# Whole-matrix 2 MB expert transfers in 16 KB lines, in place of half matrices in 8 KB lines, in the MoE stage of a hybrid decoder trunk

## The diff under test

A matrix comes as one 2 MB transfer: eight consecutive rows of gate or up, or four of down, on a partition, one line of 16 KB. It goes to its slot when the last matmul on the slot's second half is done, and TensorE waits for its one arrival before the first matmul on it. Four of each 24 matrices (`HALVED`: 8 and 20, which lie in the slot that is split in memory, and 22 and 23, the last down matrices of four pairs) still come as two transfers, now as two column ranges of the same 16 KB lines. The token columns are gathered with a stride of eight in place of four, and VectorE writes the activation directly in the order that down wants (`act_f`), so that the transposes read it without a stride.

```diff
+HALVED = (8, 20, 22, 23)
...
+        act_f = at_("act_f", 202.75, WT, P)
...
-        def fours(half):
-            return half.rearrange("p (q j) -> p j q", j=4)
+        def eights(row):
+            return row.rearrange("p (q j) -> p j q", j=KT)
...
-        def expert_count(quad, m):
-            same = [i for i in range(6 * QUAD) if expert_slot(i) == expert_slot(m)]
+        def expert_count(quad, m, h):
+            same = [i for i in range(6 * QUAD) if expert_slot(i) == expert_slot(m) and (h == 0 or i in HALVED)]
...
-                    order = [(0, 0), (0, 1), (1, 0), (1, 1)]
-                    if first_turn and m0 == 8:
-                        order = [(0, 0), (1, 0), (0, 1), (1, 1)]
+                    order = [(h, e) for e in range(2) for h in ((0, 1) if m0 + e in HALVED else (None,))]
+                    if m0 == 22:
+                        order = [(0, 0), (0, 1), (1, 0), (1, 1)]
...
-                            elif h == 1:
-                                pass
...
-                            sp.wait_ge(half_done, quad * 48 + (2 * (last_in_slot(m) - e) + 2 * h + e + 1))
-                        rows = w.shape[1] // 2
-                        src = w[bass.ds((first + pair) * 2 + e, 1), h * rows:(h + 1) * rows, :]
-                        src = src.rearrange("a (p j) n -> p (a j n)", p=P)
-                        sp.dma_start(half_slot(m, h), src).then_inc(half_loaded[s][h], 16)
+                            last = 1 if h is None else h
+                            sp.wait_ge(half_done, quad * 48 + (2 * (last_in_slot(m) - e) + 2 * last + e + 1))
+                        src = w[bass.ds((first + pair) * 2 + e, 1)].rearrange("a (p j) n -> p (a j n)", p=P)
+                        if h is None:
+                            sp.dma_start(slot[s][:, :], src).then_inc(half_loaded[s][0], 16)
+                        else:
+                            src = src[:, h * SLOT // 2:(h + 1) * SLOT // 2]
+                            sp.dma_start(half_slot(m, h), src).then_inc(half_loaded[s][h], 16)
...
-                    act.activation(xn_hi[:, t, cols].rearrange("p (j q) -> p j q", j=4), fours(x[:, t, cols]),
+                    act.activation(xn_hi[:, t, cols].rearrange("p (j q) -> p j q", j=4),
+                                   eights(x[:, t, :])[:, 4 * half:4 * half + 4, :],
...
-                    pe.wait_ge(half_loaded[expert_slot(m)][h], expert_count(quad, m))
+                    if h == 0 or m in HALVED:
+                        pe.wait_ge(half_loaded[expert_slot(m)][h], expert_count(quad, m, h))
...
-                    cols = sig[:, k // 2 * 256:(k // 2 + 1) * 256].rearrange("p (q j) -> p j q", j=2)[:, k % 2, :]
-                    last = pe.transpose(bank[0][:, k * P:(k + 1) * P], cols, ident[:, :])
+                    last = pe.transpose(bank[0][:, k * P:(k + 1) * P], act_f[:, k, :], ident[:, :])
...
-                                             fours(x[:, t, half])[:, c % 2 * 2:c % 2 * 2 + 2, :],
+                                             eights(x[:, t, :])[:, 2 * c:2 * c + 2, :],
...
-                dve.tensor_tensor(sig[:, :], bank[1][:, :], sig[:, :], ALU.mult).then_inc(expert_act, 1)
+                if not isinstance(i, int) or i > 0:
+                    dve.wait_ge(a_done, i)
+                dve.tensor_tensor(act_f.rearrange("p j q -> p q j"), bank[1][:, :].rearrange("p (q j) -> p q j", j=WT),
+                                  sig[:, :].rearrange("p (q j) -> p q j", j=WT), ALU.mult).then_inc(expert_act, 1)
```

More of the change, by code:

```diff
@@ L451, in _ @@
             load_unit(2)
-            sp.dma_start(gain_picked.rearrange("p (h j) -> p h j", j=4),
-                         g_ffn[0].rearrange("(h p j) -> p h j", p=P, j=4)).then_inc(small_loaded, 16)
+            sp.dma_start(gain_picked, g_ffn[0].rearrange("(p j) -> p j", p=P)).then_inc(small_loaded, 16)
             sp.dma_start(wr[:, :, :], w_router.rearrange("(k p) n -> p k n", p=P)).then_inc(small_loaded, 16)
@@ L1527, in rest_of_x @@
                 cols = slice(c * SEQ, (c + 1) * SEQ)
-                half = slice(c // 2 * HALF, (c // 2 + 1) * HALF)
                 dve.wait_ge(xn_split, TT * (c // 2 + 1))
```

## What the kernel has to compute

```python
def grouped_moe(h, w_router, router_bias, w_gate, w_up, w_down):
    ...                     # two experts per token, chosen inside one group of four
    y = jnp.zeros_like(t)
    for e in range(N_EXPERTS):          # 16 experts
        a = jax.nn.silu(t @ w_gate[e]) * (t @ w_up[e])     # 1024 -> 512
        y = y + (a * combine[:, e:e + 1]) @ w_down[e]      # 512 -> 1024
    return y.reshape(B, S, D)
```

## Where the time went without the edit

| what | value |
|---|---|
| time, median of three | 544.01 us |
| profiled execution: its own time | 543.26 us |
| profiled execution: span | 541.5 us |
| TensorE busy | 501.0 us (93%) |
| VectorE, ScalarE busy | 255.5 us, 201.6 us |
| HBM read, mean rate | 147.68 MB, 275 GB/s |
| granted TensorE clock, mean | 0.992 |

### Profiler output for the unedited kernel

How to read it: one execution, slowest core, us unless ns; L and a number is a source line. 1 busy time by engine, 2 the same in 40 slices (tenths; PEclk the granted TensorE clock), 3 DMA queues, 4 the chain that set the end, 5 groups by cost and what they waited for, 6 DMA issues and landing times.

```text
span 541.5 us, 6884 instructions
## 1 busy us (share of the span) xinstructions
PE 501.0 (93%) x2721; PEld 341.3 (63%) x2721; DVE 255.5 (47%) x458; ACT 201.6 (37%) x320; POOL 114.7 (21%) x75
## 2 busy tenths in 40 slices
PE   0899999999999999999999988999999999999790
PEld 0898799888998788888888553353435343533240
DVE  2775765467456786853662551221222132213035
ACT  3775643335344667755343520121012110301012
POOL 7253434423133334333533000000000000000000
PEclk9999999999999999999999999999999999999996
DMA  8996444442144444447666959999999999999952
GB/s 311 345 385 228 156 155 156 156 156 102 56 157 156 156 155 156 156 158 243 273 244 257 373 206 362 424 420 422 421 421 420 422 420 422 420 422 421 421 208 82
DMA packets 38141, 149.24 MB, mean 276 GB/s; under 512 B 3516, under 2 KB 5976, under 8 KB 25816
## 3 DMA queue, kind: packets, MB, share of 16 engines
q1 hardware_dynamic: 37904, 148.20, 69.9%
q10 hardware_dynamic: 200, 0.54, 0.3%
HBM read 147.68 MB, written 1.05 MB: 275 GB/s over the span
## 4 chain that ended last, share of the span: by engine, by line
PE 80%; DVE 8%; DMA 6%; ACT 3%; issue 2%; ACTq 0%; DVEq 0%
PE bank L1106 18%; PE bank L1117 9%; PE bank L857 9%; PE bank L859 9%; PE bank L858 9%; DMA slot<-in_w_exp_up_dram 5%; PE bank L849 4%; PE bank L850 4%; PE bank L851 4%; PE bank L1087 3%; PE bank L885 2%; PE bank L1136 1%; PE bank L1137 1%; DMA rows<-in_hg_lower_bounds_dram 1%; ACT w_hi L598 1%
## 5 line engine op out<-in xcount | busy, mean ns | idle before, releaser
L404 POOL TENSOR_TENSOR w_lo<-slot,w_hi 128x1024 fp32r<-128x1024 f32 x42 | 104.8, 2496 | 173.4 <-ACT w_hi L598 173.4
L598 ACT ACTIVATE w_hi<-slot 128x1024 fp32r<-128x1024 f32 x84 | 88.3, 1058 | 91.5 <-PE bank L859 61.1
L1106 PE MATMUL bank<-slot,picked 128*64 128x512 f32 x448 | 112.0, 593 | 2.7 <-DMA slot<-in_w_exp_gate_dram 2.7
L404 DVE TENSOR_TENSOR w_lo<-slot,w_hi 128x1024 fp32r<-128x1024 f32 x42 | 59.7, 1424 | 40.8 <-ACT w_hi L598 40.0
L1106 PEld LDWEIGHTS bank<-slot,picked 128*64 128x64 f32 x448 | 36.3, 137 | 57.3 <-issue 57.2
L857 PE MATMUL bank<-w_hi,act_hi 128*128 128x512 f32 x176 | 71.2, 404 | 0.0
L859 PE MATMUL bank<-w_hi,act_lo 128*128 128x512 f32 x176 | 68.8, 391 | 0.0
L858 PE MATMUL bank<-w_lo,act_hi 128*128 128x512 f32 x176 | 68.6, 390 | 0.0
L1117 PE MATMUL bank<-slot,a_t 128*64 128x512 f32 x256 | 57.0, 596 | 0.5 <-ACT a_t L772 0.5
L849 PE MATMUL bank<-act_hi,w_hi 128*128 128x256 f32 x160 | 46.3, 290 | 0.3 <-DVE act_lo L1240 0.3
L850 PE MATMUL bank<-act_lo,w_hi 128*128 128x256 f32 x160 | 45.7, 285 | 0.0
(11 more groups left out here) (250 smaller groups left out, 712.4 us busy)
## 6 DMA issues: line engine op xcount, KB each, us to landing
slot<-in_w_exp_gate_dram SPq DMA_DIRECT2D x32, 1024.0 KB, 14.9
slot<-in_w_exp_down_dram SPq DMA_DIRECT2D x32, 1024.0 KB, 21.0
slot<-in_w_in_dram SPq DMA_DIRECT2D x13, 2048.0 KB, 8.4
slot<-in_w_exp_up_dram SPq DMA_DIRECT2D x24, 1024.0 KB, 17.0
slot_half<-in_w_exp_up_dram SPq DMA_DIRECT2D x8, 1024.0 KB, 19.7
slot<-in_w_branch_dram SPq DMA_DIRECT2D x3, 2048.0 KB, 7.9
slot<-in_w_mem_kv_dram SPq DMA_DIRECT2D x2, 2048.0 KB, 7.7
slot<-in_w_out_dram SPq DMA_DIRECT2D x2, 2048.0 KB, 7.8
```

What stands on the lines that cost most here:

```text
L404: eng.tensor_tensor(w_lo[g % 4][:, :].rearrange(as_, n=width), src, w_hi[g % 4][:, :].bitcast(F32).rearrange(as_, n=width), ALU.subtract)\
L598: act.activation(w_hi[g % 4][:, :].rearrange(as_, n=width), src, ACT.Copy).then_inc(hi_ready, 1)
L1106: last = pe.matmul(b[e * SLOTS:(e + 1) * SLOTS, :], picked[:, k, s0 + e * SLOTS:s0 + (e + 1) * SLOTS], ws[e][:, j, :], start=(k == 0), sto ...
```

## Timing with the edit

Change in run time: +1.3%.

The changed kernel takes 550.82 us (550.70 to 551.72, four runs) against 543.89 us before (543.61 to 545.25, four runs): ratio 1.0129, 95% interval 1.0115 to 1.0143, so 6.9 us slower. The profiled execution took 550.75 us, with a span of 549.0 us.

The account below looks back on a forecast made before the run. The experts' weight stream was taken to set the end: 544.0 + 3.4 (later restart) + 3.2 (whole last up matrix) - 1.6 (longer lines) = 549.2 us, 8 in 10 between 544.8 and 552.

Parts of the forecast that it names:

- The stream restarts 3.4 us later, and nothing absorbs this.: Start of the experts: the first refill waits for a whole slot, putting the never-gapping weight stream back about 3.4 us.
- The last up matrix arrives whole, 3.2 us.: End of the last pair: 32 matmuls follow the last up arrival in place of 16, adding about 3.2 us.
- Longer lines give back 1.6 us, between nothing and 3.: Expert weight stream after the restart: 16 KB lines may raise 424 GB/s to about 430, counted as 1.6 us saved.
- The activation's and tokens' strides are neutral.: Activation write and token gathers: their changed strides were taken as neutral, counted at nothing.
- The other way out that it named: Expert weight stream: 16 KB lines reach 440 GB/s, saving about 8.5 us, 542.1 us; faster by over 0.3% had chance 0.1.

## Review

### Why the prediction was right in its sum, and which step missed

The kernel became 6.9 us slower; forecast were 5.2 us, 549.2 against 550.82 us measured, inside the range of 544.8 to 552.

**Main cause.** The weights' stream sets the end, and transfers of whole matrices make both of its ends coarser: a slot is refilled only when all of it was used, and TensorE starts on a matrix only when all of it has come. With every matrix in halves again and nothing else put back the kernel took 546.55 us, 4.3 us less. Late release in all matrices wasn't undone without late arrival; as an estimate, the 4.3 us are the 2.3 us of rate given up against 3.4 us for the arrival and so about 3.2 us for the release. The rest is the new layout of the activation: with that alone put back it took 548.39 us, 2.4 us less. With both it took 544.69 us, ratio 1.0009 (0.9998 to 1.0020) to the kernel before, so the new order of rows by itself costs about 1 us at most.

The account of the two profiled spans (541.5 and 549.0 us) is: 0.3 us later start of the experts, 1.5 us later start of the last up group behind it, 3.4 us for 32 matmuls in place of 16 behind the last arrival (7.09 against 3.65 us), 0.3 us until down starts, 2.0 us behind the last expert. That is 7.5 us; the medians lie 6.9 us apart, since the profiled execution before took 543.26 us, 0.6 less than its median.

**"The stream restarts 3.4 us later, and nothing absorbs this."** The size was right: the first refill was issued 7.08 us behind the experts' first matmul, against 3.65 us before, since it now waits for all 32 gate matmuls. The next refill, of the second pair's downs, comes late too (258 GB/s at 334 to 338 us, 424 before), and at 346 us the stream is 1.66 MB behind, 3.9 us, or 3.7 us counted from the experts' first matmul. From there on it runs at its full rate and nothing absorbs this; the faster rate takes off some 2 us, which leaves the 1.5 us of the account. But the delay isn't that of the first refill alone. With only the first three matrices that wait for a slot in halves (the second up and the two downs of the second pair, and of the sixth) the restart was back at 3.65 us, yet the rate fell to 336 GB/s at 350 to 354 us, and the kernel took 549.79 us. With nine in halves the dip moved to 370 to 378 us (348 and 365 GB/s), and it took 550.53 us, no clear gain; there the lower rate of the 8 KB pieces took about as much as the dip. TensorE's pace releases the slots in this early part, and each whole slot comes half a step late. With all matrices in halves the stream had no such dip: it held 421 GB/s in both long stretches, as before the change.

**"The last up matrix arrives whole, 3.2 us."** Right: 3.4 us in the trace after. With the second up matrix of the last pair (and of the fourth) in halves and nothing else put back the kernel took 548.61 us (547.28 to 550.0), and down started 2.9 us earlier behind the first matmul.

**"Longer lines give back 1.6 us, between nothing and 3."** Right, at 2.3 us: 427 and 428 GB/s in place of 421 over 74 and 75 us are 0.97 MB more, at 421 GB/s 2.3 us. The forecast started from 424 GB/s, read over 4 us; the long stretches before hold 421. With the same order of rows read in 8 KB pieces, in transfers of 1 MB, the rate was 421 GB/s again; length of piece and size of transfer weren't varied apart. The Trainium skill (DMA: Bandwidth & Descriptors, Where 436 GB/s comes from) puts the ceiling of the 16 ports at 435 GB/s. The trace agrees in its long stretches, which hold 421 and 428, so from 8 KB upward there was little left to win; single stretches of 2 us read up to 451 (509 to 511 us after the change).

**"The activation's and tokens' strides are neutral."** For the activation this step missed: the forecast counted nothing, and the activation's part measured 2.4 us. That is more than the 1.6 us between 549.2 and 550.82, because the faster stream gave back 0.7 us more than was counted. VectorE's write into down's order takes 1.07 us in place of 0.69:

```profile
L1603 DVE TENSOR_TENSOR act_f<-bank,sig 128x512 f32<-128x512 f32 x8 | 8.5, 1068 | 51.4 <-PE bank L1112 51.4
```

TensorE waits for it, which is about 0.3 us in the last pair. The larger part is a wait of 2.91 us in place of 0.46 before VectorE's first instruction behind the last expert, net of a second pause of 0.46 us that is gone 2.0 us. The long wait was 2.7 to 3.0 us in all five profiled kernels with the changed VectorE program, whole or halved, and 0.46 in all three without it. So it comes with that program; what in it does so stays open, the added waits and the strided write were not tried apart. VectorE branches over the loop of further expert rounds just there. The Trainium skill (Runtime: NRT & Kernel Launch, Instruction fetch mechanics) says that a taken branch to code outside the two pages held must first fetch the target by DMA. That would fit a wait for nothing shown, but no run here moved the code alone.

That the forecast of 549.2 us came so near is partly luck: the activation's 2.4 us, counted at nothing, were partly hidden by a stream that gave back 0.7 us more than counted. The other way out that it named, a stream at 440 GB/s and 542.1 us, didn't come: 428 was reached.

### What to carry to other kernels

When one stream of weights sets the end, cut transfers by when their space is released and when their data are needed, before asking about the length of a line: here 16 KB lines gave 2.3 us, and going back to halves, which gives that up, still won 4.3. A late release wasn't mended at the first places where it showed, since the next coarse release took part of the gain back and the shorter lines another part; count them all up to where the stream has a backlog. A small edit of one engine's program needs a look at its idle time in places that the edit doesn't touch, such as behind the next branch.

### What the runs showed of the hardware beyond that

- TensorE's granted clock fell to 0.50, its lower level, after single waits for a gate matrix late in the stream: after 3.54 us of idle time the group of 32 matmuls took 10.02 us, after 5.13 us 8.52 us and after 2.70 us 8.78 us, in place of 7.09. After waits of 2.40 and 2.77 us in the changed kernel's trace it stayed at 1.00, so the length of the last wait alone doesn't decide. Where the up matrix was still on its way, as with the activation put back, the fall cost nothing.
- A write of 128x512 float32 whose neighbours lie 512 bytes apart took VectorE 1.07 us, the contiguous one 0.69. The gathers of the tokens, whose stride grew from 16 to 32 bytes, hardly moved: 669 to 684 ns on VectorE, 1210 to 1219 on ScalarE. The Trainium skill (SBUF — State Buffer, Door 1: The DMA port swizzle) speaks of 16-byte lines, and of a penalty for each access that enters a new one. These medians are in line with that: both gathers entered a new line with each element before and after, the write does so only after. What the gathers would take without a stride no run shows.
